# Six runs of constant products on TensorE left out of a two-layer conformer, attention and mixture-of-experts kernel

### What is the reference?

```python
for l in range(DEPTH):                       # DEPTH = 2
    if l == 0:
        m = conformer_conv(h, ...)           # pointwise, GLU, depthwise 31 taps, LayerNorm, silu, pointwise
    else:
        m = diff_attention(h, k_shared, v_shared, ...)
    h = layernorm(ALPHA * h + m, ...)
    f = hier_moe(h, ...)                     # top group, then top 2 of its 4 experts, SwiGLU of width 512
    h = layernorm(ALPHA * h + f, ...)
    if l == 0:
        k_shared, v_shared = rope(h @ kv_w_k), h @ kv_w_v
```

### What was edited?

The function with the constant products and its calls are taken out: 4 products after each of the three sums of squares, 8 ahead of the first gather of each layer, 4 after the attention heads. No wait, no other instruction and no buffer changes.

```diff
-            def keep_warm(bank, n):
-                for _ in range(n):
-                    pe.matmul(ps[:, bank, :], ident, const[:, 0:512], start=True, stop=True)
-
             def add_squares(turn, squares, T):
...
                 last.then_inc(sem("var_ready"), 1)
-                keep_warm(4, 4)
...
                 pe.wait_ge(sem(f"tok_ready{l}"), 2 * TILES[l])
-                keep_warm(2, 8)
                 pe.wait_ge(sem("tab_ready"), l + 1)
                 gather(l, 0, True, range(TILES[l]))
...
                 if u >= 2:
                     values(u - 2)
-            keep_warm(4, 4)
```

### Where does the old version spend its time?

The page is one execution under the profiler, slowest core; times in us unless marked ns, Lnnn a source line. Parts: engine busy times, 40 slices in busy tenths (PEclk is TensorE's granted clock), DMA queues, the critical chain, the costliest instruction groups (busy, mean ns, idle before and its releaser), DMA issues.

```text
span 826.9 us, 17693 instructions
## 1 busy us (share of the span) xinstructions
PE 706.8 (85%) x6878; PEld 457.8 (55%) x6879; DVE 310.4 (38%) x932; ACT 217.8 (26%) x528; POOL 20.2 (2%) x38
## 2 busy tenths in 40 slices
PE   4999989988989989895569999969973899998864
PEld 4887858744555545652158457757741455554431
DVE  0499961262212222221355117861252122222215
ACT  1312741241222212110331014653140122222230
POOL 0000000000000000000200001100000000000001
PEclk9999989989999999997769999979987899999996
DMA  9997041503799699997399834120626974927904
GB/s 300 366 392 290 1 140 58 197 0 109 286 391 401 231 404 373 360 350 282 120 390 387 336 126 181 41 114 0 214 91 256 396 289 166 406 94 258 369 32 153
DMA packets 94858, 193.30 MB, mean 234 GB/s; under 512 B 8144, under 2 KB 22329, under 8 KB 94825
## 3 DMA queue, kind: packets, MB, share of 16 engines
q1 hardware_dynamic: 80880, 176.24, 58.0%
q10 hardware_dynamic: 11673, 8.10, 3.2%
q0 software_dynamic: 2272, 8.52, 2.8%
HBM read 181.84 MB, written 11.01 MB: 233 GB/s over the span
## 4 chain that ended last, share of the span: by engine, by line
PE 57%; DVE 19%; DMA 14%; issue 5%; ACT 4%; SPq 1%; POOL 0%; DVEq 0%; ACTq 0%; POOLq 0%
PE ps L638 16%; DMA ring<-in_moe_w 10%; DVE work L1095 9%; PE ps L659 8%; PE ps L565 4%; PE ps L537 4%; PE ps L548 3%; PE ps L718 3%; PE ps L737 3%; PE ps L610 2%; PE ps L476 2%; PE ps L621 2%; PE ps L510 2%; DMA ring<-in_conv_w_pw 1%; DMA work<-ybuf,pos_i 1%
## 5 line engine op out<-in xcount | busy, mean ns | idle before, releaser
L638 PE MATMUL ps<-ring,work 128*32 128x256 f32 x2816 | 171.3, 397 | 37.9 <-issue 29.4
L638 PEld LDWEIGHTS ps<-ring,work 128*32 128x32 f32 x2816 | 103.0, 114 | 98.9 <-issue 53.8
L827 ACT ACTIVATE work<-ps 128x256 f32<-128x256 f32 (+3 forms) x154 | 52.2, 353 | 223.7 <-PE ps L659 95.7
L1293 DVE TENSOR_TENSOR work<-work,ps 64x256 f32<-64x256 f32 x44 | 18.7, 425 | 226.0 <-ACT work L913 226.0
L659 PE MATMUL ps<-ring,work 128*32 128x256 f32 x1408 | 89.8, 383 | 0.5 <-DMA ring<-in_moe_w 0.5
L1095 DVE SCALAR_TENSOR_TENSOR work<-work,wdw 128x272 f32<-128x272 f32 x180 | 74.9, 494 | 0.0
L610 PE MATMUL ps<-tok,work 128*32 128x256 f32 x928 | 64.4, 384 | 0.0
L476 PE MATMUL ps<-xT,ring 128*128 128x272 f32 x256 | 61.0, 401 | 2.5 <-DMA ring<-in_conv_w_pw 1.9
L659 PEld LDWEIGHTS ps<-ring,work 128*32 128x32 f32 x1408 | 38.9, 109 | 33.5 <-DVE work L1295 10.4
L476 PEld LDWEIGHTS ps<-xT,ring 128*128 128x128 f32 x256 | 49.5, 194 | 13.3 <-issue 2.0
L913 ACT ACTIVATE work<-ps 64x256 f32<-64x256 f32 x44 | 16.5, 375 | 138.1 <-PE ps L638 138.1
(11 more groups left out here) (216 smaller groups left out, 744.2 us busy)
## 6 DMA issues: line engine op xcount, KB each, us to landing
ring<-in_moe_w SPq DMA_DIRECT2D x138, 1024.0 KB, 11.6
ring<-in_conv_w_pw SPq DMA_DIRECT2D x12, 1024.0 KB, 11.9
ybuf<-work ACTq DMA_DIRECT2D x44, 128.0 KB
ybuf<-const POOLq DMA_DIRECT2D x2, 2048.0 KB, 7.8
ring<-in_kv_w_k SPq DMA_DIRECT2D x4, 1024.0 KB, 8.4
ring<-in_kv_w_v SPq DMA_DIRECT2D x4, 1024.0 KB, 10.8
ring<-in_attn_w_q SPq DMA_DIRECT2D x4, 1024.0 KB, 10.8
ring<-in_attn_w_o SPq DMA_DIRECT2D x4, 1024.0 KB, 12.3
```

Source lines behind the costliest of these rows:

```text
L638: last = pe.matmul(ps[SLOTS * q:SLOTS * (q + 1), 0, 0:256], xTg[:, k, :], w[:, k, (q % 2) * 256:(q % 2 + 1) * 256], start=(k == 0), stop=( ...
L827: return act.activation(dst, src, ACT.Copy)
```

### How fast was the old version?

| | |
|---|---|
| time, median of 3 runs | 829.5 us (826.46 to 831.18) |
| profiled execution, its time and its span | 828.99 us, 826.9 us |
| TensorE busy, mean granted clock | 706.8 us (85%), 0.933 of full speed |
| VectorE, ScalarE busy | 310.4 us, 217.8 us |
| DMA | 193.30 MB, mean 234 GB/s |
| line 503 (the constant products) | 64 matrix instructions, 33.1 us |

### Faster or slower?

The edit cost 0.99% of the run time.

The kernel without the products takes 838.26 us (median of 8 runs, 834.27 to 839.87) against 829.97 before (8 runs); the ratio is 1.0099, with a 95% interval from 1.0072 to 1.0126, so between 6.0 and 10.5 us slower. The profiled execution took 839.52 us.

The account below looks back on a forecast made before the run. Bound: a chain alternating between TensorE and short ScalarE/VectorE stages, with TensorE's clock falling when idle. Terms 2.4, 2.4, two of 1.8, and 1.5 plus 1 less 1.9 give about 9 us: 838.5 us, 8 in 10 between 833.5 and 842.5.

Parts of the forecast that it names:

- The clock falls in the waits of 3.7 to 4 us at four places: Without the runs TensorE idles 3.7 to 4 us at four places; its clock falls at each, one restart costing about 2.4 us.
- 2.4 us on the product behind the convolution's norm: Line 537, 14.93 us before, was to take 2.4 us more because TensorE's clock restarts.
- 1.8 us on each router product: Each of the two router products, 4.05 us and partly paced by ScalarE, was to take about 1.8 us more.
- 2.4 us after the attention heads, on the same kind of product: After the attention heads, the same 2.4 us as on line 537 was to be added.
- Layer 0's gather: 1.9 us earlier, 1.5 us longer, the first item 1 us longer: Layer 0's mixture: 1.5 us more for the gather, some 1 us for the first item, less 1.9 us from starting earlier.
- Nothing from layer 1's gather, since the first item waits for weights: Layer 1's gather gain stays hidden: its first item waits until 642.77 us, 15 us idle, for weights.
- Nothing absorbs it: The loss of about 9 us lies in stages the later weight stream waits for, so all of it reaches the time.

### Why was the prediction right, and which of its terms were off?

The change leaves out TensorE's six runs of products on constants. The time forecast was 838.5 us, within 833.5 to 842.5, and 838.26 was measured, against 829.97 before. The reason forecast was that the clock of an idle TensorE falls and that the next products pay for it. That is what the trace shows: behind the wait that ended at 124.7 us the granted clock was 0.52 for 5.8 us, which is the lower level of 1.2 GHz for nearly all of the stretch, and was 1.00 there before.

The main cause is the three runs after the sums of squares. With those alone left out the kernel took 838.73 us against 830.33 (+5.1 to +11.0 us), as much as the whole change; with those alone put back into the changed kernel it took 832.84 against 830.33 (-0.6 to +4.2). Each of these runs had filled a wait in which ScalarE and VectorE finish the LayerNorm. It ended 0.3 to 0.4 us before the stage released TensorE, so it cost no time, and its removal freed none. In the trace with these three left out, the products behind the waits account for 4.5 us of the 8.1; another 2.0 us went into two branches of TensorE's instruction stream, which were longer in all seven traces of changed kernels (below).

The Trainium skill says on its page "TensorE: Matmul & The Clock Gate", under "What's actually happening", that the array's clock is held down by default and that activity releases it. The trace agrees: after 3.87 us of idling the product began at the lower level, and after some 5.5 us of work it ran at 1.00.

Step by step:

- **The clock falls in the waits of 3.7 to 4 us at four places.** It was at the lower level behind all four, but only at the three LayerNorms did it fall in the wait or up to 1.1 us behind it. At the attention heads it had been at 0.50 from 557 us on, 5.9 us before the wait began, while the short products of the last heads ran. In the kernel before it fell likewise at 552.1 us and rose during the run of constants. So at that place the run did not hold the clock up; the clock came back while it went through. In the three traces without this run the transposes behind it began at 0.50, in the four with all of it at 1.00. This run also ended with the stage and not before it: VectorE was done at 561.45 us, and TensorE began at 561.64.
- **2.4 us on the product behind the convolution's norm.** It paid 2.72 us in the changed kernel (17.65 against 14.93) and 1.69 in both traces in which only the runs after the squares were left out. The price is half of the time that the product spends at the lower level, 5.5 us in the first case and 3.4 in the others. It moves from run to run, and 2.4 lay inside.
- **1.8 us on each router product.** Too much: 1.46 and 1.27 us. Each ran 3.4 us at the lower level, of which half is 1.7 us. That the rest was time spent waiting for ScalarE's chunks anyway is likely and not shown.
- **2.4 us after the attention heads, on the same kind of product.** Mis-sized and put in the wrong place: 1.35 us, all on the 16 transposes that come first (3.68 against 2.18 us). The clock was back before the long product began, which took 14.08 us as before. In the trace with only the runs after the squares put back, that product took 15.97 us on top of slow transposes, so this place paid 1.35 or 3.2 us.
- **Layer 0's gather: 1.9 us earlier, 1.5 us longer, the first item 1 us longer.** The first two hold (1.74 and 1.29 us). The third failed: the first item took 5.35 us in both traces, because it already began behind a wait of 2.24 us and partly at the lower clock before. In the trace the place gave 0.47 us back instead of costing 0.6. With only these runs left out the kernel took 830.78 us against 828.86 (-0.7 to +5.2 us), which settles no sign.
- **Nothing from layer 1's gather, since the first item waits for weights.** The reason was wrong. All weights of the item's first product had landed 2.8 us before it began in the kernel before and 4.1 us in the changed one. Most of the 15.2 and 17.6 us of idling went into two branches in TensorE's own instruction stream, 9.5 us together before and 12.1 after. The gather and its transposes ended 0.6 us sooner behind the router product, yet the item began 1.8 us later.
- **Nothing absorbs it.** The terms as measured add up to 6.3 us, the time grew by 8.3 (6.0 to 10.5). In the trace of the change the shift against before was 4.45 us at the end of layer 0's router product and 4.55 at the end of its last item, so the weight stream in between gave nothing back. The 2 us above the sum are within the interval, and no term of the prediction stands for them. In the trace 1.8 us lie ahead of layer 1's first item, where the two branches took 2.6 us longer. They were longer than in the one trace of before in all seven traces of changed kernels, also where nothing near them was changed, so the cause stays open.

The forecast of about 9 us thus came near a measured 8.3 in part by luck: one of its terms was 0.3 us too small, two were too large by 0.3 and 0.5, one by 1.05, and one had the wrong sign, while 2 us of the measured time have no term. It was the mechanism and the choice of places that held, more than the sum, and the reason given for layer 1's gather did not.

### What carries over to other kernels?

Ask of work without a use not what it costs but when it ends: a run that ends before the engine's next release is off the path, and on TensorE it may hold up the clock for what follows. If a run is to bridge a wait, size it to the release: half the products after the sums of squares and after the heads left some 2.1 us of idling and lost about as much as leaving all six runs out (+7.0 and +8.3 us between the medians). And price the restart by the instructions that come first behind the wait; short ones can take the slow stretch on themselves and spare the long product. Before an idle stretch is called a wait for a transfer, compare when the transfer landed with when the work began.

### What did the runs show that was not expected?

With 2 products in place of 4, TensorE lost its clock at three places with waits of 2.10 to 2.16 us and kept it at a fourth with 1.99 us. In the original kernel a wait of 2.57 us ahead of an item of layer 0 was followed by 5.35 us for the item, in the changed kernel the same wait, 2.60 us, by 3.66 us. The same wait can thus go either way, and one trace can't price it.

The mean granted clock over the span does not rank these kernels. It was 0.921 with only the gathers' runs left out, at 1.9 us above the median of before, and 0.928 with only the runs after the squares left out, at 8.4 us above: in the first the clock is low mostly while TensorE waits anyway (0.50 from 612.7 to 646.8 us, of which TensorE idles for 17.0 at a stretch).
